# State products, bias and first attention scores moved beside the values' projection, in a program of one block

**Trace summary.** The page is one execution under the profiler, slowest core; times in us unless marked ns, Lnnn a source line. Parts: engine busy times, 40 slices in busy tenths (PEclk is TensorE's granted clock), DMA queues, the critical chain, the costliest instruction groups (busy, mean ns, idle before and its releaser), DMA issues. The chain is left out here.

```text
span 1031.9 us, 12104 instructions; the slowest of 8 cores (1023.7 to 1031.9 us)
## 1 busy us (share of the span) xinstructions
PE 983.4 (95%) x4517; PEld 802.9 (78%) x4517; DVE 696.1 (67%) x870; ACT 448.8 (43%) x682; POOL 382.2 (37%) x203
## 2 busy tenths in 40 slices
PE   5989999999999999999999999999999998899895
PEld 4867888888888888887788888887777877667674
DVE  5797867766867867656778767742888526568543
ACT  6744334234244243243343334641437423586554
POOL 0246636636735645315544134100100006016453
PEclk9999999999999999999999999999999999999899
DMA  8304332332332332299963335003326208999990
GB/s 244 82 1 153 112 94 102 112 102 92 113 102 92 113 102 92 94 301 308 317 170 109 92 92 152 1 1 102 87 82 173 13 1 179 310 290 281 301 279 22
DMA packets 100652, 141.03 MB, mean 137 GB/s; under 512 B 20497, under 2 KB 68818, under 8 KB 99186
## 3 DMA queue, kind: packets, MB, share of 16 engines
q1 hardware_dynamic: 91378, 122.79, 39.6%
q10 hardware_dynamic: 9024, 17.30, 5.5%
q0 software_dynamic: 192, 0.16, 0.1%
HBM read 119.43 MB, written 20.81 MB: 136 GB/s over the span
## 5 line engine op out<-in xcount | busy, mean ns | idle before, releaser
L89 PE MATMUL bank<-b_hi,a_w_hi 128*128 128x512 f32 x560 | 218.7, 391 | 5.5 <-ACT gate_acc L409 3.9
L91 PE MATMUL bank<-b_hi,a_w_lo 128*128 128x512 f32 x560 | 218.3, 390 | 0.0
L90 PE MATMUL bank<-b_lo,a_w_hi 128*128 128x512 f32 x560 | 218.3, 390 | 0.0
L89 PEld LDWEIGHTS bank<-b_hi,a_w_hi 128*128 128x128 f32 x560 | 105.5, 188 | 28.2 <-issue 6.3
L89 PE MATMUL bank<-down_hi,act_hi 128*128 128x512 f32 x308 | 120.3, 391 | 2.6 <-DVE down_lo L825 2.2
L91 PEld LDWEIGHTS bank<-b_hi,a_w_lo 128*128 128x128 f32 x560 | 105.4, 188 | 22.0
L90 PEld LDWEIGHTS bank<-b_lo,a_w_hi 128*128 128x128 f32 x560 | 105.6, 189 | 21.7
L91 PE MATMUL bank<-down_hi,act_lo 128*128 128x512 f32 x308 | 120.0, 390 | 0.0
L90 PE MATMUL bank<-down_lo,act_hi 128*128 128x512 f32 x308 | 119.9, 389 | 0.0
L800 POOL TENSOR_TENSOR down_sum<-down,down 128x1024 f32<-128x1024 f32 (+1 forms) x30 | 74.4, 2480 | 107.9 <-DVE down_lo L825 96.2
L346 POOL TENSOR_TENSOR a_w_sum<-raw_up 128x512 f32<-128x512 f32 x50 | 68.8, 1381 | 114.3 <-PE bank L91 80.5
(11 more groups left out here) (298 smaller groups left out, 1913.9 us busy)
## 6 DMA issues: line engine op xcount, KB each, us to landing
raw_act<-act_scratch ACTq DMA_DIRECT2D x30, 512.0 KB, 5.4
act_scratch<-act_sums SPq DMA_DIRECT2D x11, 1280.0 KB, 4.7
proj_raw<-w_in SPq DMA_DIRECT2D x48, 256.0 KB, 5.2
raw_up<-w_up SPq DMA_DIRECT2D x11, 1024.0 KB, 7.5
f_raw<-w_gate SPq DMA_DIRECT2D x11, 1024.0 KB, 13.0
f_raw<-w_up SPq DMA_DIRECT2D x11, 1024.0 KB, 16.9
f_down<-w_down SPq DMA_DIRECT2D x11, 1024.0 KB, 12.8
raw_gate<-w_gate SPq DMA_DIRECT2D x10, 1024.0 KB, 5.5
```

Source lines behind the costliest of these rows:

```text
L89: pe.matmul(out, w_hi, r_hi, start=first, stop=False)
L90: pe.matmul(out, w_hi, r_lo, start=False, stop=False)
L91: return pe.matmul(out, w_lo, r_hi, start=False, stop=last)
```

**Starting point.**

| | us |
|---|---|
| three timed runs | 1037.66, 1109.19, 1161.10 (median 1109.19) |
| profiled execution, its own time | 1033.65 |
| its span, slowest core (eight cores: 1023.7 to 1031.9) | 1031.9 |
| TensorE, VectorE, ScalarE, GpSimd busy in the span | 983.4, 696.1, 448.8, 382.2 |
| DMA in the span | 141 MB, mean 137 GB/s |

**Task.**

```python
def mlstm_chunkwise(q, k, v, log_i, log_f):      # one direction, chunks of L = 64, state carried on
    ...
    C_loc = jnp.einsum('bhnl,bhnld,bhnle->bhnde', w, v, k)
    n_loc = jnp.einsum('bhnl,bhnle->bhne', w, k)
    ...                                          # C0, n0, m0: scan over the chunks, stabilised by a running maximum
    s = jnp.einsum('bhnld,bhnsd->bhnls', q, k) * jnp.exp(D - m_t[..., None])
    num = jnp.einsum('bhnls,bhnsd->bhnld', s, v) + sc_inter[..., None] * jnp.einsum('bhnde,bhnle->bhnld', C0, q)
    den = jnp.sum(s, axis=-1) + sc_inter * jnp.einsum('bhne,bhnle->bhnl', n0, q)
    return (num / jnp.maximum(jnp.abs(den), jnp.exp(-m_t))[..., None]).reshape(B, H, T, d)

def na_mixer(q, k, v, gq, gk, rpb):              # 16 rows of 64; each query sees a window of 8 x 16 keys
    ...                                          # q, k: RMS norm per head, gains
        s = jnp.einsum('bhcd,bhrcwd->bhcrw', q_r, k_win).astype(jnp.float32)
        s = s + bias[None].astype(jnp.float32)
        p = jax.nn.softmax(s.reshape(B, NA_HEADS, GRID_W, kh * NA_KW), axis=-1)
        return jnp.einsum('bhcrw,bhrcwd->bhcd', p, v_win)

def reference(x, ...):                           # x: 1 x 1024 x 1024, float32
    x = x + 0.5 * swiglu(rmsnorm(x, norm_ffn1[l]), w1_gate[l], w1_up[l], w1_down[l])
    proj = rmsnorm(x, norm_mix[l]) @ w_in[l]
    c_ml, v_ml, o_ml, g_ml, q_na, k_na, v_na = jnp.split(proj, SPLITS, axis=-1)
    y_ml = mlstm_mixer(c_ml, v_ml, o_ml, g_ml + b_gates[l], ...)     # 4 heads x 128, both directions added
    y_na = na_mixer(q_na, k_na, v_na, gq_na[l], gk_na[l], rpb[l])    # 8 heads x 64
    x = x + jnp.concatenate([y_ml, y_na], axis=-1) @ w_out[l]
    x = x + 0.5 * swiglu(rmsnorm(x, norm_ffn2[l]), w2_gate[l], w2_up[l], w2_down[l])
    return rmsnorm(x, norm_final[l])
```

**Modification.** The two blocks become one; the semaphores of the first stage are cleared by GpSimd and used again by the last stage. The keys are weighted once, by the sum of both directions' weights; the products of keys and values are formed chunk by chunk inside the values' projection (`tensor_within`, `tensor_beside`), whose tiles come in another order, and VectorE adds each to the state of its direction, with a 0 or 1 from `order` (`take_state`). The attention's bias, chunk 0 of the last weights and most of the output weights are fetched during that projection. The scores of the first two attention steps and the block's own scores stand there too. The loop has the scores three steps ahead, the turn one ahead, then the values; the output products of the first rows and the split of chunk 0 stand in it. Gate and up weights have four places instead of three. The normalised input of the projection is kept by halves and tiles of tokens, so that its places come free for the output weights. The order of the queues of VectorE and ScalarE follows; their moved operations are left out below.

```diff
+        pool.sem_clear(spent).then_inc(recycled, 1)
...
+                if s == V_ML and kd == KD // 2:
+                    sh.mixers.tensor_within(pe, n - first_v)
...
+            if s == V_ML:
+                sh.mixers.tensor_beside(pe, n - first_v)
...
+        sp.wait_ge(sh.recycled, 1)
+        prefetch.load_down(sp, 0)
+        sp.wait_ge(sh.u_ready, MLH)
         sp.dma_start(gn[:].rearrange("p h e -> p (h e)"), gn_dram.rearrange("o h e -> (o h e)").partition_broadcast(P))\
           .then_inc(gn_loaded, 16)
         prefetch.ffn_gain(sp)
-        prefetch.mix_weights(sp)
+        width = 2 * GRID_W - 1
+        sp.wait_ge(sh.tile_done, sh.first_v + 3)
+        for h in range(NAH):
+            sp.dma_start(bias[heads[h % 2], h // 2],
+                         bass.AP(tensor=rpb_dram.tensor, offset=h * ROWS * SLOTS * width,
+                                 ap=[[1, GRID_W], [width, ROWS * SLOTS], [1, GRID_W]])).then_inc(bias_loaded[h // 2], 16)
+        sp.wait_ge(keys_done, NC - 1)
+        prefetch.load(sp, 0)
+        for rows in reversed(range(4)):
+            sp.wait_ge(sh.tile_done, sh.first_v + V_ORDER.index(rows) + 1)
+            prefetch.mix_weights(sp, rows)
         sp.wait_ge(sums_done, DIRS)
-        sp.wait_ge(bias_ready, PAIRS)
-        prefetch.weights(sp)
+        for c in range(1, 3):
+            prefetch.load(sp, c)
...
+    def take_state(dve, j):
+        dve.wait_ge(local_done, j + 1)
+        if j:
+            dve.wait_ge(state_added, TAKEN * j)
+        for d in range(DIRS):
+            side = sh.sides[:, d, KEY_ORDER[j]:KEY_ORDER[j] + 1]
+            for half in range(2):
+                part = state[:, d, 2 * half:2 * half + 2]
+                found = banks[6 + half][:, 0:2 * (MLD + 1)].rearrange("p (h e) -> p h e", h=2)
+                if j == 0:
+                    dve.tensor_scalar(part, found, side, None, ALU.mult).then_inc(state_added, 1)
+                else:
+                    dve.scalar_tensor_tensor(out=part, in0=found, scalar=side, in1=part, op0=ALU.mult, op1=ALU.add)\
+                       .then_inc(state_added, 1)
+    def weigh_keys(dve, j):
+        c = KEY_ORDER[j]
+        dve.wait_ge(keys_done, j + 1)
+        weights = key_cols[:].rearrange("p (h c) -> p h c", h=MLH)[:, :, c]
+        dve.tensor_tensor(keys[:, c - 1], key_bank(j)[:].rearrange("p (h e) -> p h e", h=MLH),
+                          weights.unsqueeze(2).to_broadcast([P, MLH, MLD]), ALU.mult).then_inc(keys_ready, 1)
...
+    def vector_first(dve):
+        dve.wait_ge(own_done, 2)
+        dve.tensor_scalar(k_t[:].rearrange("p h t -> p (h t)"), banks[3][:], MLD ** -0.5, None, ALU.mult).then_inc(k_read, 1)
+        dve.wait_ge(units.cols_ready, 4)
+        dve.tensor_tensor(key_cols[:], w_cols[:, FWD], w_cols[:, BWD], ALU.add).then_inc(key_cols_ready, 1)
+        dve.wait_ge(key_cols_ready, 1)
+        weigh_keys(dve, 0)
+        weigh_keys(dve, 1)
+        take_state(dve, 0)
+        weigh_keys(dve, 2)
+        weigh_keys(dve, 3)
+        take_state(dve, 1)
+    def vector_second(dve):
+        take_state(dve, 2)
+        weigh_keys(dve, 4)
+        weigh_keys(dve, 5)
+        take_state(dve, 3)
+        weigh_keys(dve, 6)
+        dve.wait_ge(rest_turned, 1)
...
+        take_state(dve, 5)
+        maxima(dve, 1)
+        normalise(dve, 0)
+        take_state(dve, 6)
...
-        maxima(0)
+        maxima(dve, 2)
+        normalise(dve, 1)
         absorb(0)
-        normalise(0)
-        maxima(1)
-        normalise(1)
+        absorb(1)
         read_turned(0)
-        absorb(1)
-        maxima(2)
         for n in range(STEPS):
-            if n:
-                read_turned(n)
             if n + 2 < STEPS:
-                normalise(n + 2)
+                normalise(dve, n + 2)
             if n + AHEAD < STEPS:
-                maxima(n + AHEAD)
+                maxima(dve, n + AHEAD)
+            if n + 1 < STEPS:
+                read_turned(n + 1)
...
+                prefetch.low(dve, 0, [n - 4])
...
+    def local_state(pe, j):
+        c = KEY_ORDER[j]
+        pe.wait_ge(keys_ready, j + 1)
+        sh.wait_read(pe, sh.first_v + V_ORDER.index(c))
+        if j == 0:
+            pe.wait_ge(units.cols_ready, 4)
+            pe.wait_ge(units.ones_ready, 3)
+        else:
+            pe.wait_ge(state_added, TAKEN * j)
+        for h in range(MLH):
+            last = pe.matmul(local(h), keys[:, c - 1, h], sh.v[:, c, h], start=True, stop=True)
+        last.then_inc(local_done, 1)
...
+    def own_scores(pe):
+        pe.wait_ge(keys_ready, NC - 1)
+        for h in range(MLH):
+            last = pe.matmul(score_bank[:, h * P:(h + 1) * P], k_t[:, h], q_t[:, h], start=True, stop=True)
+        last.then_inc(scores_done, 1)
+    def tensor_within(pe, i):
+        if i == 3:
+            local_state(pe, 1)
+        if i == 4:
+            local_state(pe, 3)
+        if i == 5:
+            turn_keys(pe, 0)
+            turn_keys(pe, 1)
+        if i == 6:
+            scores(pe, 0)
+        if i == 7:
+            local_state(pe, 6)
+    def tensor_beside(pe, i):
+        if i == 0:
+            own_queries_and_keys(pe)
+        if i == 1:
+            other_keys(pe, 0)
+            other_keys(pe, 1)
+        if i == 2:
+            local_state(pe, 0)
+            other_keys(pe, 2)
+            other_keys(pe, 3)
+        if i == 3:
+            local_state(pe, 2)
+            other_keys(pe, 4)
+            other_keys(pe, 5)
+        if i == 4:
+            other_keys(pe, 6)
+            turn_rest(pe)
+        if i == 5:
+            turn_keys(pe, 2)
+            turn_keys(pe, 3)
+            local_state(pe, 4)
+        if i == 6:
+            local_state(pe, 5)
+            own_scores(pe)
+            scores(pe, 1)
...
-        states(0)
-        scores(0)
+        scores(pe, 2)
         sums(0)
-        scores(1)
-        states(1)
+        sums(1)
         turn(0)
-        sums(1)
-        scores(2)
-        turn(1)
         for n in range(STEPS):
-            if n and n + AHEAD < STEPS:
-                scores(n + AHEAD)
-            if n and n + 1 < STEPS:
+            if n + AHEAD < STEPS:
+                scores(pe, n + AHEAD)
+            if n + 1 < STEPS:
                 turn(n + 1)
+            if n == 3:
+                pe.wait_ge(y_ready, MLH)
+                for h in range(MLH):
+                    last = pe.transpose(y_bank[:, h * P:(h + 1) * P], y_ml[:, h], ident[:])
+                last.then_inc(y_turned, 1)
+            if n == 5:
+                pe.wait_ge(y_read, 1)
+                pe.wait_ge(prefetch.mix_loaded[0], 32)
+                mix_rows(pe, 0, range(MLH), 0, KD - 1)
+            if n == 6:
+                pe.wait_ge(n_max, 2 * (STEPS - 1))
+                mix_rows(pe, 1, range(MLH), 0, KD - 1)
+            if n == 7:
+                pe.wait_ge(n_read, 2)
+                pe.wait_ge(prefetch.mix_loaded[1], 32)
+                for half in range(HALVES):
+                    mix_rows(pe, half, range(MLH, MLH + 2), 0, KD - 1)
...
+    SLOT = (0, 1, 2, 0, 3, 1, 2, 0, 3, 1, 2)
...
-        for c in range(RING, COUNT):
-            sp.wait_ge(w_ready, 2 * (c - RING + 1))
-            weights.load(sp, c)
-            sp.wait_ge(d_ready, c - RING + 1)
-            weights.load_down(sp, c)
+        load_weights(sp, 3)
+        sp.wait_ge(mixed, HALVES)
+        weights.load_down(sp, 1)
+        weights.load(sp, 4)
+        weights.load_down(sp, 2)
+        for c in range(5, COUNT):
+            load_weights(sp, c)
+            load_down(sp, c - 2)
+        load_down(sp, COUNT - 2)
+        load_down(sp, COUNT - 1)
...
-            for pair in range(PAIRS):
-                last = pe.matmul(mixed_in.mix_bank[half][:], mixed_in.y_na[:, pair],
-                                 weights.mix[:, MLH + pair, half * BANK:(half + 1) * BANK], start=False, stop=(pair == PAIRS - 1))
-            last.then_inc(mixed, 1)
+            mixed_in.mix_rows(pe, half, range(MLH + 2, KD), 0, KD - 1).then_inc(mixed, 1)
...
-    run(nc, first, second)
-    mem.clear_semaphores()
+    second = second_half(nc, mem, sh, units, first, down, spent, x, norm_mix, w_in, b_gates, conv_w, conv_b,
+                         gq, gk, w_q, w_k, halo, order, ident, banks)
+    mem.recycled = mem.spent
     weights = Prefetch(mem, w_out, w2_gate, w2_up, w2_down, norm_ffn2)
-    mixers = mix(nc, mem, sh, units, rpb, gn, ident, banks, weights)
+    mixers = sh.mixers = mix(nc, mem, sh, units, rpb, gn, ident, banks, weights)
     last = finish(nc, mem, sh.x, mixers, weights, norm_final, out, out_stored, ident, banks)
-    run(nc, mixers, last)
+    run(nc, (first, second, mixers, last))
...
```

More of the change, by code:

```diff
@@ L98, in __init__, with run @@
         self.sync, self.gpsimd, self.scalar, self.vector, self.tensor = sync, gpsimd, scalar, vector, tensor
-def run(nc, first, second):
+def run(nc, phases):
     with nc.Block() as block:
@@ L105, in _ @@
         def _(sp):
-            first.sync(sp)
-            second.sync(sp)
```

(194 more changed lines are left out.)

453 lines of the change are left out of this document (167 added, 286 removed).

**Effect.** Run time went down by 0.64%.

The changed kernel took 1030.43 us (median of five runs, 1029.71 to 1084.56) against 1037.66 us (median of five, 1036.52 to 1161.10). The ratio is 0.9936, 95% interval 0.9916 to 0.9955: 0.6% faster, where 3.4% was forecast.

What follows compares the result with a forecast made beforehand. The prediction took the last weights' DMA stream to bind, by a little over TensorE: restart at 890, 96 us of transfers to 986, a 15 us tail, a span of about 1001; forecast 1002 us, range 984 to 1055.

Steps and rivals of the forecast that it cites:

- 25 us that were to be gained ahead of the last FFN: From the projection to the last output products: these were to end at about 890 instead of 914.6 us.
- the 1001 of the forecast: Whole kernel's span: last weights' stream ending at 986 us, then an estimated tail of 15 us.
- the rival: In-order waits in the projection stall TensorE some 3 us at seven places; stream restarts at 910, about 1036 us; no own chance.
- The step "112 products become 28, 3.2 us": Values' projection: 28 state products at 0.115 us instead of 112; with the scores it grows about 6 us, to 855.
- The step "a loop of 28 us, and 4 of the 16 output products, 2 us behind it": Attention loop and after: about 28 us with chunk 0's split, then 4 output products in 2 us, ending about 890.
- The step from the stream to the end: Last FFN: the other 27.8 MB at 288 GB/s take 96 us from 890 to 986, then a 15 us tail.
- the floor under the stream: TensorE alone, with 83 us busy work plus the tail's, would allow about 990, so DMA binds by a little.

**Why the prediction was wrong.**

It forecast 1002 us (984 to 1055) and the measured time, 1030.43, lay inside that range, but the forecast change of 36 us was 7. The direction was right. Times at a place in the program are those of the slowest core of each profiled run, unless medians are named; "the SiLU" are ScalarE's 11 instructions that mark the chunks of the last feed-forward step (FFN).

**The main cause.** Of 25 us that were to be gained ahead of the last FFN, 7.5 arrived there (its first SiLU at 916.3 instead of 923.8 us, medians of the cores), and the last FFN, which was to end in a shorter tail, took 3.8 us more (96.5 instead of 92.8 us from first to last SiLU). The gain was first spent in the projection and the loop, and then in part given back, because the stream of the last weights stood still for 23 us and went on behind the loop's end in an order that made seven of the 11 chunks wait. The span was 27 us longer than the 1001 of the forecast: 18 us because the mixing (attention and output products) ended at 908.0 instead of 890, and 9 us because what follows took 120 us instead of 111.

**What acted as forecast.** The stretch between the projection and the loop, 29 us with TensorE busy for 22.8, went away: the sums were done 4.7 us behind the end of the projection instead of 25.9. No wait for weighted keys or states appeared inside the projection: TensorE was busy for 64.0 of 64 us, so the seven stalls of the rival, which gave 1036 us, did not come true. Its time lay nearer all the same, since the stream restarted late (904, where it had said 910) for another reason, the longer loop.

**The step "112 products become 28, 3.2 us" was mis-sized.** A row counts instructions, and a float32 product is two of them. The 112 rows were 56 products and became 28, which is 56 rows and 7.4 us. With the two first scores and the block's own, the slab of the values took 64.0 us instead of 55.3 (from its first product to its last), and it began 2.8 us later on the core shown: it ended 11.5 us later (10.3 by the medians of the cores), not 6.

**The step "a loop of 28 us, and 4 of the 16 output products, 2 us behind it" failed.** It read the 16 rows of 6.87 us behind the old loop as all 16 output products. They were 8; the other 8 stood in the old loop and were part of its 30 us. So the change moved 4 products, not 12, and the 4 that stayed behind took 3.67 us, not 2. The moved ones were taken as free, but the loop's next values begin as each group ends (at 892.43 behind the group from 888.99 to 892.6): with all 12 products of the loop left out, 10.8 us of TensorE, the first SiLU came 9.5 us and the kernel's end 8.9 us earlier. So the 3.6 us that left the place behind the loop came back inside it. The loop took 37.2 us from the first turn (to 866.1) to the last values (903.4), not 28. An estimate from the rows accounts for it: the 30 us of the old loop, 3.6 for the 4 products, 2.0 for a turn and the first values, which used to stand ahead of 878, and 1.7 for a granted clock of 0.95 on this core (from the sums to the loop's end 37.8 us here and on the two others at 0.95, 36.1 on the five at 1.00). Of the 18 us by which the mixing ended later than forecast, 5.9 are the projection's (860.9 instead of 855), 9.2 the loop's, 2.6 the last products' with a wait of 1.0 ahead of them, and 0.3 the sums' and the first turn's.

**The step from the stream to the end failed in two ways.** It saw the pause, but took its end to be 890 and the tail behind the stream to be 15 us. First, the transfer of chunk 3 waits for the loop's last result, so the stream went on at 904, and 30 us followed its end. With chunks 3 and 4 issued from 897 on, the last FFN took 89.5 us from first to last SiLU instead of 96.5, and the time was mostly 1024 to 1027 us. With the same bytes in another order, down weights ahead of the gate and up weights of the chunk two later, it took 90.1 us and the kernel 1025.4 to 1026.0. In the changed kernel ScalarE's queue waited 29.0 us for down weights, and chunks 8 to 10 were still to be done when the stream ended.

Second, the floor under the stream was taken from TensorE's busy time (83 us in the old stretch of 90, an end at about 990). With 7.3 MB of the stream left out and no wait for a transfer, the FFN still took 87.7 us from first to last SiLU and the kernel 1020 us: the stream's pause and order are worth 8.9 us together, not the 24 that the bytes alone would give. The next 5.9 us are VectorE's splits of the gate and up weights, which wait for GpSimd's subtraction of the down weights. With GpSimd's subtraction cut to an eighth the FFN took 81.8 us, which is 8.2 a chunk, on all eight cores. This floor was in neither the forecast nor its rival.

**What stays open.** How much of the late start of the values' slab (2.8 us, on different cores) belongs to the new program in one block was not tried, nor what the pause would cost if chunk 0 were split earlier. The earlier restart and the other order were not tried together, and no run put back the 4 moved products alone.

**What to carry to other kernels.**

When work is moved ahead of a loop, follow the transfer queue and not only the engines: what the transfers wait for (here the loop's last result) decides whether the gain reaches the end, and the place of each tensor in the stream decides what every chunk waits for. Count the products in the program before pricing them by rows of a trace: here a row was half a product, and two terms of the sum were wrong by it. Work put between the steps of a loop, in the queue of the engine that carries it, can count nearly in full (9.5 of 10.8 us here); only idle time of that engine at that place, in the trace, makes it free. A floor is the slowest chunk without waits for transfers, with all engines running beside each other; the busy time of one engine is only its lower bound.

**What the runs showed of the hardware.**

VectorE's subtraction of two 128x2048 tiles took 2.27 us where GpSimd was not subtracting tiles of the same size when it began, and up to 6.4 us where it was; GpSimd's took 4.6 us, or up to 6.4 where VectorE's was running when it began. The two take turns rather than slow each other: with the 7.3 MB left out VectorE's, begun at 958.54, ended 2.14 us behind GpSimd's, and the one begun at 955.39 kept its 2.27 us though GpSimd's began at 955.74. The Trainium skill says on its page "GPSIMD Engine Reference", section "Key points", that GpSimd shares its SBUF interfaces with VectorE, with contention with DVE instructions "with two SBUF inputs"; the trace agrees, and shows the size here: the one that begins second takes longer by about what is left of the first.

A float32 product of 128x128 by 128x512 stood in the trace as two TensorE rows, 0.45 us apart (8 rows in 3.60 us).

A pause of 23 us in a stream that otherwise ran at a share of 0.98, together with that stream's order, cost the last FFN 8.9 us, since the chunks behind it had a floor of 87.7 us of their own.
